# The matrix-memory heads of an mLSTM layer taken two at a time: joint scores, another block order, joint denominators

**Profiler page.** How to read it: one execution, slowest core, us unless ns; L and a number is a source line. 1 busy time by engine, 2 the same in 40 slices (tenths; PEclk the granted TensorE clock), 3 DMA queues, 4 the chain that set the end, 5 groups by cost and what they waited for, 6 DMA issues and landing times.

```text
span 2169.1 us, 31266 instructions
## 1 busy us (share of the span) xinstructions
PE 2111.2 (97%) x12437; PEld 1793.9 (83%) x12437; DVE 1595.6 (74%) x2456; ACT 905.9 (42%) x1401; POOL 468.4 (22%) x395
## 2 busy tenths in 40 slices
PE   6999999999999999999999999999999999999998
PEld 3887778888888878899999877778888888859998
DVE  6786666799778986777988776778976675687465
ACT  3313332342333342445444546654223333365454
POOL 0001220322301010213351263233222011214301
PEclk9999999999999999999999999999999999999999
DMA  9442224446675653345766452222765552515552
GB/s 321 164 146 89 77 78 155 156 155 233 235 251 193 213 176 122 117 147 195 235 232 199 131 157 68 68 97 94 246 222 189 193 182 71 116 40 153 178 188 85
DMA packets 250248, 345.35 MB, mean 159 GB/s; under 512 B 31168, under 2 KB 181608, under 8 KB 249336
## 3 DMA queue, kind: packets, MB, share of 16 engines
q1 hardware_dynamic: 248864, 339.11, 48.3%
q10 hardware_dynamic: 1240, 4.24, 0.6%
HBM read 342.23 MB, written 1.10 MB: 158 GB/s over the span
## 4 chain that ended last, share of the span: by engine, by line
PE 87%; DVE 6%; ACT 3%; issue 2%; POOL 1%; DMA 1%; SPq 0%; DVEq 0%; POOLq 0%; ACTq 0%
PE PS L818 25%; PE PS L820 25%; PE PS L819 25%; DVE w_l L1935 2%; PE PS L1282 1%; PE PS L1099 1%; PE PS L1122 1%; PE PS L1108 1%; DVE a_l L2122 1%; DVE work L2112 1%; PE PS L1308 1%; PE PS L873 1%; PE PS L1400 1%; ACT w_h L1481 1%; PE PS L868 1%
## 5 line engine op out<-in xcount | busy, mean ns | idle before, releaser
L818 PE MATMUL PS<-a_h,w_h 128*128 128x512 f32 (+1 forms) x2560 | 878.2, 343 | 9.1 <-DVE a_l L2067 4.9
L820 PE MATMUL PS<-a_h,w_l 128*128 128x512 f32 (+1 forms) x2560 | 871.3, 340 | 0.0
L819 PE MATMUL PS<-a_l,w_h 128*128 128x512 f32 (+1 forms) x2560 | 871.2, 340 | 0.0
L1935 DVE TENSOR_TENSOR w_l<-ring,w_h 128x1024 fp32r<-128x1024 f32 (+1 forms) x406 | 519.8, 1321 | 257.3 <-ACT w_h L1481 256.5
L1481 ACT ACTIVATE w_h<-ring 128x1024 fp32r<-128x1024 f32 (+1 forms) x408 | 401.0, 1033 | 449.2 <-PE PS L820 446.2
L818 PEld LDWEIGHTS PS<-a_h,w_h 128*128 128x128 f32 x2560 | 486.1, 190 | 88.5 <-issue 32.9
L820 PEld LDWEIGHTS PS<-a_h,w_l 128*128 128x128 f32 x2560 | 486.1, 190 | 54.3
L819 PEld LDWEIGHTS PS<-a_l,w_h 128*128 128x128 f32 x2560 | 486.2, 190 | 52.4
L2709 POOL TENSOR_TENSOR hid<-hid 128x256 f32<-128x256 f32 (+1 forms) x128 | 144.0, 1129 | 384.3 <-ACT hid L1463 307.2
L1463 ACT ACTIVATE hid<-PS 128x512 f32<-128x512 f32 (+1 forms) x124 | 61.7, 501 | 300.7 <-PE PS L820 300.7
L1998 DVE CUSTOM_DVE_ANT_0 ring<-ring,work 128x1024 f32<-128x1024 f32 x132 | 172.5, 1325 | 0.7 <-DVE mod L1998 0.7
(11 more groups left out here) (248 smaller groups left out, 2870.8 us busy)
## 6 DMA issues: line engine op xcount, KB each, us to landing
ring<-in_w_ff SPq DMA_DIRECT2D x64, 1024.0 KB, 5.5
ring<-in_ffn_w SPq DMA_DIRECT2D x64, 1024.0 KB, 5.4
ring<-in_ada_w_2T SPq DMA_DIRECT2D x44, 1024.0 KB, 5.0
ring<-in_w_in SPq DMA_DIRECT2D x42, 1024.0 KB, 5.4
ring<-in_w_modT SPq DMA_DIRECT2D x28, 1024.0 KB, 5.0
ring<-in_w_mod SPq DMA_DIRECT2D x20, 1024.0 KB, 5.2
ring<-in_mlstm_w_in SPq DMA_DIRECT2D x12, 1024.0 KB, 5.7
ring<-in_w_o SPq DMA_DIRECT2D x8, 1024.0 KB, 5.3
```

The lines of the kernel that those rows point to most:

```text
L818: nc.tensor.matmul(out, stat[0], mov[0], start=start, stop=False, **kw)
L819: nc.tensor.matmul(out, stat[0], mov[1], start=False, stop=False, **kw)
L820: return nc.tensor.matmul(out, stat[1], mov[0], start=False, stop=stop, **kw)
L1935: V.tensor_tensor(w_l[:, n % 2, c], ring[:, slot_of[split_raw[n]], c], w_h[:, n % 2, c].bitcast(F32), ALU.subtract).then_inc(s_wl, 1)
```

**Timings so far.**

- median of 3 runs: 2171.17 us (2171.03 to 2171.18)
- profiled execution, first to last instruction: 2169.1 us
- TensorE busy in it: 2111.2 us (97%)
- VectorE, ScalarE, GpSimd busy: 1595.6, 905.9, 468.4 us
- phase m_heads with the first tile of to_h: 1283.78 to 1449.85 us of the span

**Task.**

```python
d = b[..., :, None] - b[..., None, :] + li[..., None, :]      # decay arguments, masked
m_t = jnp.maximum(jnp.max(d, axis=-1), inter)
wq = jnp.exp(d - m_t[..., None]) * jnp.einsum("bhctd,bhcsd->bhcts", q_c, k_c)
num = jnp.einsum("bhcts,bhcse->bhcte", wq, v_c) + ...
den = jnp.sum(wq, axis=-1) + ...
h = num / jnp.maximum(jnp.abs(den), jnp.exp(-m_t))[..., None]
...
hs = hf + flip(hb)                                             # both directions
hn = hs * lax.rsqrt(jnp.mean(hs * hs, axis=-1, keepdims=True) + NORM_EPS)
out = (hn * head_norm * jax.nn.sigmoid(o)) @ w_out
```

**Change tried.** Blocks are put in another order: `block_of(b)` takes two heads together, and for each query tile first the one head, then the other. So four wide blocks follow each other, then four narrow ones. `pair_qk` issues the scores of both heads of a pair one behind the other (rows 0 to 63 and 64 to 127 of the same chunk, banks 3 and 4) with one wait: the weights of both blocks of the pair before must have been made. DVE takes the weights of both blocks, then one set of three operations on both denominators, then joins both. ACT scales both. `values` now works on each head's two blocks, a block apart. The decay rows of four heads are kept at once in four places, and loaded in three bursts. The ends of two heads run side by side, in one another's neighbouring blocks; `ended(b, since)` says which head's last block lies `since` blocks back. The first tile of `to_h` takes its means at chunks 2 and 4 instead of 3.

```diff
+        def block_of(b):
+            return 2 * (b // 8) + b % 2, b % 8 // 2
+
+        def ended(b, since):
+            return block_of(b - since)[0] if b >= since and (b - since) % 8 >= 6 else None
...
-                    def qk(b):
-                        hh, qt = b // 4, b % 4
-                        if b >= 2:
-                            pe.wait_ge(s_W, b - 1)
...
+                    def pair_qk(j):
+                        (hh, qt), c0 = block_of(2 * j), 0 if j % 4 < 2 else LAT
+                        if j:
+                            pe.wait_ge(s_W, 2 * j)
+                        for a in range(2):
+                            rows = slice(HD * a, HD * a + HD)
+                            mm = nc.tensor.matmul(PS[:, 3 + a, 0:ALL - c0], mq[rows, hh // 2, P * qt:P * qt + P],
+                                                  mk[rows, hh // 2, c0:ALL], start=True, stop=True)
+                        mm.then_inc(s_qk, 1)
...
-                    qk(0)
-                    qk(1)
+                    pair_qk(0)
                     for b in range(n):
-                        if b + 2 < n:
-                            qk(b + 2)
                         dense(b)
+                        if b % 2 == 0 and b + 2 < n:
+                            pair_qk(b // 2 + 1)
                         turn(b)
-                        if b % 2 == 0 and b:
-                            values(b // 2 - 1)
-                        if b % 4 == 2 and b > 4:
-                            mean_square(b // 4 - 1)
+                        if b and block_of(b - 1)[1] % 2:
+                            values(b - 1)
+                        if ended(b, 3) is not None:
+                            mean_square(ended(b, 3))
```

ScalarE and GpSimd (their loops alone):

```diff
                     for b in range(n):
-                        scale(b)
+                        if b % 2 == 0:
+                            scale(b)
+                            scale(b + 1)
                         if b + 2 < n:
                             decay(b + 2)
...
+                        if ended(b, 2) is not None:
+                            head_out(ended(b, 2))
+                        if ended(b, 6) is not None:
+                            norm_and_gate(ended(b, 6))
...
-                        if qt == 3 and hh >= 1:
-                            log_variance(hh - 1)
+                        if ended(b, 4) is not None:
+                            log_variance(ended(b, 4))
...
                     for b in range(n):
                         if b + 2 < n:
                             args(b + 2)
-                        if b % 4 == 1 and b >= 4:
-                            square_out(b // 4 - 1)
+                        if ended(b, 2) is not None:
+                            square_out(ended(b, 2))
```

VectorE:

```diff
+                    def pair_denominators(j):
+                        hh, qt = block_of(2 * j)
+                        dn, rc = den[:, :, 0, :], den[:, :, 1, :]
+                        dve.wait_ge(s_W, 2 * j + 2)
+                        step(V.scalar_tensor_tensor(out=rc, in0=dn, scalar=-1.0, in1=dn, op0=ALU.mult, op1=ALU.max))
+                        step(V.tensor_tensor(rc, rc, tm[:, 1, qt, hh:hh + 2, :], ALU.max))
+                        V.reciprocal(rc, rc).then_inc(s_rc, 1)
...
+                    for b in range(0, n, 2):
+                        weigh(b)
+                        weigh(b + 1)
+                        pair_denominators(b // 2)
+                        value_copy(b - 1)
+                        for x in (b, b + 1):
+                            if ended(x, 5) is not None:
+                                exponent(ended(x, 5))
+                        joined(b)
+                        joined(b + 1)
+                        value_copy(b)
+                        for x in (b, b + 1):
+                            for i in range(2):
+                                t = tile_to_prepare(x, 2 + i)
+                                if t is not None:
+                                    split_half(ph["s"] + t, i)
+                            if ended(x, 7) is not None:
+                                normed(ended(x, 7))
+                            if ended(x, 9) is not None:
+                                rest_out(ended(x, 9))
```

More of the change, by code:

```diff
@@ L357, in build @@
         s_dec = sem("m_decay_rows_stored")
-        s_rows = [sem(f"m_decay_rows_loaded_{i}") for i in range(2)]
+        s_rows = [sem(f"m_decay_rows_loaded_{i}") for i in range(4)]
         s_qk = sem("m_qk_done")
@@ L1758, in _ @@
                             act.wait_ge(s_dec, 16)
-                            load_rows(0)
-                            load_rows(1)
+                            for hh in range(4):
+                                load_rows(hh)
                         if i == 0:
@@ L1854, in _ @@
                         turned(b)
[L1855 to L1860, removed]
+                    for last in (head_out, log_variance, norm_and_gate, round_out):
+                        last(MH - 2)
+                        last(MH - 1)
                 elif kind == "s_in":
@@ L2517, in _, with weigh @@
                     dve.wait_ge(s_tm, 1)
-                    for b in range(n):
-                        hh, qt = b // 4, b % 4
-                        nk = ALL if qt < 2 else CTX
+                    def weigh(b):
+                        nk = ALL if block_of(b)[1] < 2 else CTX
                         dve.wait_ge(s_A, b + 1)
-                        dn, rc = den[:, b % 2, 0, :], den[:, b % 2, 1, :]
-                        x0, x1 = mbuf(b)[:, 0, 0:nk], mbuf(b)[:, 1, 0:nk]
[L2524 to L2538, removed]
-                            copy_unit(ph["steps"][i]["u"] + j, mv[:, j, 128 * i + 128:128 * i + 384], slice(0, 256))
[L2540 to L2545, removed]
-                                split_half(ph["s"] + t, i)
-                        if qt == 2 and hh >= 2:
-                            normed(hh - 2)
-                        if qt == 0 and hh >= 3:
-                            rest_out(hh - 3)
@@ new lines, in weigh @@
+                        dve.wait_ge(s_qk, b // 2 + 1)
+                        for d in range(2):
+                            x = mbuf(b)[:, d, 0:nk]
+                            ins = V.tensor_tensor_reduce(x, x, PS[:, 3 + b % 2, 0:nk], 1.0, 0.0, ALU.mult, ALU.add,
+                                                         den[:, b % 2, 0, d:d + 1])
+                        ins.then_inc(s_W, 1)
+                    def pair_denominators(j):
[5 more added lines that the diff above has]
+                        V.reciprocal(rc, rc).then_inc(s_rc, 1)
@@ new lines, in joined, with value_copy @@
+                    def joined(b):
+                        nk = ALL if block_of(b)[1] < 2 else CTX
+                        x0, x1 = mbuf(b)[:, 0, 0:nk], mbuf(b)[:, 1, 0:nk]
+                        dve.wait_ge(s_scaled, b + 1)
+                        V.scalar_tensor_tensor(out=x0, in0=x1, scalar=den[:, b % 2, 1, 1:2], in1=x0, op0=ALU.mult, op1=ALU.add
+                                               ).then_inc(s_P, 1)
+                    def value_copy(b):
+                        if b >= 0 and piece(b) is not None and piece(b)[0] % 2:
+                            i, j = piece(b)
+                            copy_unit(ph["steps"][i]["u"] + j, mv[:, j, 128 * i + 128:128 * i + 384], slice(0, 256))
```

87 lines of the change are left out of this document (45 added, 42 removed).

**Estimate beforehand.** PE, busy 97% of the span, was taken as the bound. In the stretch 144.5 work + 26.1 waits + 4.5 clock = 175.1 us against 166.1, 9.0 more: 2171.2 + 9.0 = 2180.2 us, range 2164 to 2185.

**After the run.** The edit cost 0.62% of the run time.

The changed kernel takes 2185.1 us (median of 4 runs, 2184.3 to 2186.62) against 2171.18 for the kernel before (4 runs): ratio 1.0062, 95% interval 1.0048 to 1.0076. It is 13.9 us slower, where 9.0 was forecast; the time lies 0.1 us above the upper end of the range.

What follows compares the result with a forecast made beforehand.

Steps and rivals of the forecast that it cites:

- PE's work at the full clock: From first score matmul to end of the output projection's first tile: PE's 161.1 us of work falls by 16.6 to 144.5.
- waits at the three places: Blocks 8 to 11, 16 to 19 and 24 to 27: PE waits 6.8, 7.3 and 7.3 us, together 21.4.
- waits elsewhere: PE waits 1.0 us at the start, 1.3 at the second pair, 1.4 at `turn(31)`, 1.0 at the last `rest_out`: 4.7.
- clock: Behind three waits of 5 us and more the clock halves, costing 1.5 us each: 4.5 us, bounds 0 to 6.
- Scores: Scores of two heads on two row halves cost what one costs, so 16 of 32 score groups vanish: 16.6 us.
- The leash: Pairs leave less time to prepare blocks; engine steps added in series at blocks 16 to 19 reach `turn(18)` at 16.3 us, PE at 9.8.
- The denominators at the port: At each of the three places GpSimd's instructions hold VectorE's operations on the denominators: ready at 11.05 instead of 9.65, 1.4 us lost.
- Edits at nothing: Extra row loads at the start, bursts of three, and 16 saved sets of denominators on DVE neither cost nor gain time.
- scores in series: Rival: the two heads' scores on PE do not overlap, 10.2 us more: 2190; chance 0.04.
- faster: Rival: head ends do not hold the transposes; three waits of 1.3 us each, clock up: 2158; chance 0.17.
- no change: Rival: waits are there, but POOL delays no denominators and the clock stays up: 2171.5; chance 0.18.
- somewhat slower: Rival: only one holds of POOL delaying no denominators and the clock staying up: 2175 to 2177; chance 0.13.

Runs made afterwards that it cites:

- the scores apart: The kernel with both, plus one 128x128 transpose of the identity between the scores of a pair's two heads: 2175.98 us, ratio 1.0015.
- the kernel with both: The changed kernel with `exponent` moved behind the pair's two joining operations and each `square_out` done one block later: 2164.21 us, ratio 0.9968.
- `exponent` behind: The changed kernel with VectorE doing `exponent` of a finished head behind its pair's two joining operations instead of ahead: 2174.31 us, ratio 1.0012.
- filled waits: The changed kernel with 28, 34 and 34 extra identity transposes on TensorE ahead of the transposes of blocks 10, 18 and 26: 2181.56 us, ratio 1.0045.

**Why the prediction was right in its sign and too small.**

| term | forecast | measured |
|---|---|---|
| PE's work at the full clock | 144.5 | 152.10 - 14.6 / 2 = 144.8 |
| waits at the three places | 21.4 | 5.13 + (0.43 + 6.09) + (2.07 + 6.08) = 19.8 |
| waits elsewhere | 4.7 | 27.7 - 19.8 = 7.9 |
| clock | 4.5 | 14.6 / 2 = 7.3 |
| sum | 175.1 | 179.8 |

*Scores.* 16.6 us were forecast to leave PE; 161.09 - 144.8 = 16.3 left it, and the scores apart brought 16.7 back, 16 transposes among them.

*The leash.* The serial sum held. At the three places `exponent` waits for `log_variance` (2.77, 3.72 and 3.40 us), and the first transpose behind it waits 5.13, 6.09 and 6.08, to which the waits for scores at the same place (0.43 and 2.07) add. At the second place, for which the sum was written out, the reciprocals end at 1367.84:

```profile
1367.66 0.18 DVE L2557 RECIPROCAL den<-den 128x4 f32<-128x4 f32 x1
```

The transposes come 15.7 us behind that (16.3 forecast), and PE idles there from 9.6 us on (9.8). The total of 21.4 is nearer than its parts: 6.8, 7.3 and 7.3 were forecast, and 5.1, 6.5 and 8.2 came, so that misses of both signs in part cancel. The third place has 2.07 us for the weights, where the sum as written out, at the second, has 0.7: `rest_out` stood ahead of them on VectorE, and with it moved, in the kernel with both edits, the wait that was left there (1.35) was gone. Both members of the series that the sum named, `square_out` and `exponent`, were shown to set the end: moving `square_out` took 7.6 us away, moving `exponent` 10.8, moving both 20.9.

*The denominators at the port.* Forecast: 1.4 lost at each place. At each of the three L2556 took 1.19 us where it takes 0.16 undisturbed, and at the first it ended with `args` (1335.41 and 1335.38). That is 1.03 lost, and 0.08 more in L2555; the first operation was hardly held. The Trainium skill, SBUF — State Buffer, section "Who interferes with whom", makes the one that starts later wait for the whole instruction of the one that started first; the trace agrees, in the other direction too: `args(11)`, begun 0.09 us behind a split of 1.23, took 2.27 instead of 1.28. That second collision was not in my sum.

*Waits elsewhere.* This term was the most too small, by 3.2. The start (1.02), the second pair (1.16), `turn(31)` (1.49) and the last `rest_out` (0.80) came as forecast, 4.5 against 4.7. What I left out are smaller ones: 0.31 at the start, and ahead of the first two places 0.67 and 1.02, 0.41 and 0.95.

*The clock.* This term was too small as well, by 2.8. I took 1.5 us a place from a row with a wait of 2.16 us, 16 products at half speed. Behind waits of 5 to 6 us the clock stayed at half for 4.3, 4.9 and 5.4 us of work, 7.3 us in loss, over my upper bound of 6. The 4.7 that the sum lacked are 2.8 of the clock, 3.2 of the waits elsewhere and 0.3 of PE's work, less 1.6 that the three places were shorter.

*Edits at nothing.* The denominators in pairs cost nothing, as forecast, though one reason given for it is wrong: VectorE, called an engine that waits more than it works, was busy for 113.7 of 166.1 us. The row loads were not quite nothing. The second block is now one of another head, so its rows are needed at once, and the chain of the kernel after goes through their load:

```profile
1276.75 8.43 DMA bias<-decay_rows
...
1285.25 1.28 POOL work L2831
```

Its `args` waited 0.72 us for them, and ScalarE 0.28 for the `args`; by this chain the first transposes' wait of 1.02 would have been some 0.3 us shorter without it (an estimate, no run tried it).

Of the rivals, *scores in series* is refuted by the chain, *faster* by the waits; *no change* needed the clock up and no delay at the port, *somewhat slower* one of the two, and neither was so.

**What to carry to other kernels.**

A change that takes work from the bounding engine and lengthens a round trip is priced by the series, not by busy shares: write the trip down engine by engine, and ask of each instruction in it whether it has to stand ahead of the next one in its queue. Here two reorderings, of `exponent` and `square_out`, turned +13.9 us into -7.4. An instruction moved ahead in an in-order queue brings along its own wait, not only its duration.

**What was not expected of the hardware.**

The length of a wait alone does not tell how long the clock stays low. At the first two places of `exponent` behind, waits of 2.56 and 2.55 us were followed by 3.41 us at 0.50, 1.7 us of loss; at its third place waits of 2.07 and 2.55 us, with the scores between them, by 5.88 us of work at half the clock, 2.9 us of loss, more than behind any of the waits of 5 to 6 us in the changed kernel (2.1 to 2.7):

```profile
1415.69:1422.52 6.83, 5.88 (x14) 4.17 (x15) 5.10 (x14) 5.87 (x11) 1.26 (x1) 0.50 0.00 0
```

And a short wait goes one way or the other. In the kernel with filled waits 2.24 us were followed by half the clock at the second place and by the full one at the third. The same wait of 2.12 us elsewhere in the program was followed by the full clock in the changed kernel (1867.60 to 1871.00) and by half of it in the kernel with both (1845.03 to 1848.44). Windows of the two, each in its own fence:

```profile
1867.60:1871.00 3.40, 3.37 (x15) 2.83 (x16) 3.22 (x8) 1.50 (x4) 0.00 (x0) 1.00 1.17 214
```

```profile
1845.03:1848.44 3.41, 3.41 (x10) 2.63 (x9) 3.04 (x9) 1.82 (x4) 0.00 (x0) 0.50 1.13 214
```

Such a stretch, 142.60 to 146.01 in the changed kernel's profile (0.50; in that of the kernel before 1.00), long before the changed code, is also where the 1.56 us ahead of the stretch were lost; it stood in four of the nine profiles, and these four begin the changed stretch at 1285.2 to 1285.3, the other five at 1283.1 to 1284.1. Each is worth some 1.6 us, so differences of that size between two profiles are not yet an effect of an edit; what decides between one and the other was not found.
